# Four pairs of weight tiles of a float32 projection, half of their contraction as seven block products

**Profile.** How to read it: one execution, slowest core, us unless ns; L and a number is a source line. 1 busy time by engine, 2 the same in 40 slices (tenths; PEclk the granted TensorE clock), 3 DMA queues, 4 the chain that set the end, 5 groups by cost and what they waited for, 6 DMA issues and landing times. The chain is left out here.

```text
span 373.5 us, 5659 instructions
## 1 busy us (share of the span) xinstructions
PE 366.1 (98%) x2262; PEld 341.5 (91%) x2262; DVE 269.9 (72%) x354; ACT 204.2 (55%) x354; POOL 115.9 (31%) x62
## 2 busy tenths in 40 slices
PE   7999999999999999999999999999999999999994
PEld 7999889998999999899899998999998889988883
DVE  4998893422347656438646999688389999869986
ACT  6986823752452452456659923964749218470522
POOL 1031770361341220624185053502451673000000
PEclk9999999999999999999999999999999999999999
DMA  8995034521120142413310102612305014030353
GB/s 280 398 408 232 0 115 115 189 93 57 58 91 23 56 120 78 152 57 106 122 58 0 58 0 59 240 44 112 114 1 170 2 56 146 25 118 0 109 199 146
DMA packets 18938, 41.13 MB, mean 110 GB/s; under 512 B 4408, under 2 KB 8800, under 8 KB 18656
## 3 DMA queue, kind: packets, MB, share of 16 engines
q1 hardware_dynamic: 18768, 40.70, 31.4%
q10 hardware_dynamic: 144, 0.08, 0.1%
HBM read 35.90 MB, written 4.87 MB: 109 GB/s over the span
## 5 line engine op out<-in xcount | busy, mean ns | idle before, releaser
L486 PE MATMUL ps<-x_hi,w_hi 128*128 128x344 f32 x450 | 146.4, 325 | 0.0
L486 PE MATMUL ps<-x_hi,w_lo 128*128 128x344 f32 x450 | 143.8, 320 | 0.0
L486 PE MATMUL ps<-x_lo,w_hi 128*128 128x344 f32 x450 | 143.7, 319 | 0.0
L486 PEld LDWEIGHTS ps<-x_hi,w_hi 128*128 128x128 f32 x450 | 84.6, 188 | 3.2 <-issue 3.0
L1228 POOL TENSOR_TENSOR w_lo<-w_stage,w_hi 128x1024 fp32r<-128x1024 f32 x17 | 43.1, 2538 | 135.4 <-ACT w_hi L850 121.0
L486 PEld LDWEIGHTS ps<-x_lo,w_hi 128*128 128x128 f32 x450 | 84.6, 188 | 0.2
L486 PEld LDWEIGHTS ps<-x_hi,w_lo 128*128 128x128 f32 x450 | 84.6, 188 | 0.0
L1352 DVE TENSOR_TENSOR zT<-ps,rstdB 128x344 f32<-128x344 f32 x33 | 16.8, 513 | 34.7 <-PE ps L486 34.6
L850 ACT ACTIVATE w_hi<-w_stage 128x1024 fp32r<-128x1024 f32 x17 | 17.8, 1054 | 21.1 <-PE ps L486 21.1
L926 ACT ACTIVATE probs<-ps,negm 128x256 f32<-128x256 f32 x32 | 14.9, 472 | 11.2 <-DVE negm L1469 10.9
L939 ACT ACTIVATE probsT<-ps 128x512 f32<-128x512 f32 x8 | 4.8, 600 | 25.3 <-PE ps L619 25.3
(11 more groups left out here) (330 smaller groups left out, 795.2 us busy)
## 6 DMA issues: line engine op xcount, KB each, us to landing
w_stage<-in_w_tiles SPq DMA_DIRECT2D x17, 512.0 KB, 3.7
mixT<-in_xT SPq DMA_DIRECT2D x8, 516.0 KB, 8.5
x_ring<-in_x_all SPq DMA_DIRECT2D x6, 512.0 KB, 4.2
o_y<-zT SPq DMA_DIRECT2D x5, 512.0 KB, 2.9
zT<-in_w_mem SPq DMA_DIRECT2D x4, 512.0 KB, 11.9
cache<-in_kc SPq DMA_DIRECT2D x8, 256.0 KB, 3.1
cache<-in_vcT SPq DMA_DIRECT2D x8, 256.0 KB, 3.3
spread<-p_rows SPq DMA_DIRECT2D x16, 128.0 KB, 3.1
```

What stands on the lines that cost most here:

```text
L486: last = pe.matmul(ps[:, bank, 0:GN], w[:, slot, wk], xx[:, k, cols], start=(x == 0 and n == 0), stop=(x == KT - 1 and n == 2))
```

**Old kernel.**

- time, median of 3 runs: 375.35 us (375.26 to 375.56)
- profiled execution: 375.22 us, span 373.5 us
- PE busy: 366.1 us (98%), 2262 matmuls
- VectorE (DVE) busy: 269.9 us (72%)
- ScalarE (ACT) busy: 204.2 us (55%)
- GpSimd (POOL) busy: 115.9 us (31%)
- granted TensorE clock: 0.999

**Computes.**

```python
def mixer_layer(x, mk, mv, ...):                      # x: 1024 prompt rows and 8 sample rows, 1024 wide
    h = rmsnorm(x, g_pre)
    z = h @ w_in                                      # 1024 x 2432, float32: 19 tiles of 128 columns
    u, v, ga, xb, gb, q, gc = split(z)                # tiles in the kernel's order: q gc xb v ga gb u
    out_a = spatial_gate(u, rmsnorm(v), w_s, b_s) * silu(ga)
    xc = causal_conv(xb, conv_buf, w_conv, b_conv)
    out_b = rg_lru(xc, h0, w_a, b_a, w_x, b_x, lam) * silu(gb)
    out_c = cross_attend(q, mk, mv) * silu(gc)        # softmax over 256 memory tokens, 4 heads x 64
    return x + rmsnorm(concat(out_a, out_b, out_c) @ w_out, g_post)
```

**Modification.** Tiles 4 to 11 are taken in pairs. Of the eight steps of the contraction the last four stay as they were; the first four, together with the two tiles and the two halves of the rows, form a 2 by 2 by 2 block product done by seven products instead of eight (Winograd's form), from sums of weight blocks (four per pair, GpSimd) and sums of x blocks (T1 to T4, made once before attention from x loaded a second time in four loads). A chunk of attention now has a stage of half a pair: 42 matmuls in block products and 48 in plain ones, each of 258 rows (SUB), where it had 72 matmuls of 344. Partial results are passed between PSUM banks by one ScalarE copy (seed) and by VectorE copies and adds. The sigmoids of gc move from before attention into its first chunk, and the load of the gate weights from early on to the last chunk. Some semaphores are merged.

```diff
+ATT0, ATT1 = 4, 12
+N_GEMM = N_TILES - (ATT1 - ATT0)
+HALF, SUB = TT // 2, TT // 4
+BLOCKS = 8
...
+        T3, T2, T1, T4 = range(4)
+        t_raw_x = [by_k(t) for t in (mixT[:, 0, :], t_sums[:, TT:2 * TT], zT[:, 9, :], zT[:, 10, :])]
+        t_high_x = [by_k(t) for t in (mixT_r[:, 1, :], t_sums_r[:, 0:TT], x_r[:, 0:TT], x_r[:, TT:2 * TT])]
+        t_low_x = [by_k(t) for t in (mixT_r[:, 0, :], t_sums_r[:, TT:2 * TT], z_r[:, TT:2 * TT], z_r[:, 2 * TT:3 * TT])]
...
+        W1, W7, W6, W2, W5, W4, W3 = range(7)
+        s_high = hq + [more[0], more[1], z_r[:, 512:768]]
+        s_low = lq + [more[2], more[3], z_r[:, 768:1024]]
+        s_from = [a11, lqf[1], lqf[2], a12, a21, a22, a11]
+        Z_OF = {4: 2, 5: 3, 6: 4, 7: 5, 8: 6, 9: 7, 10: 2, 11: 3}
+
+        def banks(s):
+
+            return ((0, 2, 1), (1, 0, 2), (2, 1, 0))[s % 3]
...
+            load_x_half(x_ring[:, 0, :], 0, 0)
+            load_x_half(t_sums[:, TT:2 * TT], 2, 1)
+            load_blocks(0)
+            sp.wait_ge(memsq_done, MT)
+            load_x_half(zT[:, 9, :], 0, 1)
+            sp.wait_ge(rstdp_done, NG)
+            load_x_half(zT[:, 10, :], 2, 0)
+            load_plain(0)
             sp.wait_ge(kv_done, 2)
...
-            def two_chunks(i):
...
-            for i in range(NPAIR):
-                two_chunks(i)
+            def block(bank, n, x, first):
+
+                hi, lo = s_high[n], s_low[n]
+                for k in range(2):
+                    wk = slice(k * P, (k + 1) * P)
+                    for part, (w, xx) in enumerate(((hi, x[0]), (hi, x[1]), (lo, x[0]))):
+                        last = pe.matmul(ps[:, bank, 0:SUB], w[:, wk], xx[:, k, :], start=(first and k == 0 and part == 0),
+                                         stop=(k == 1 and part == 2), skip_group_check=True)
+                return last
+
+            def plain(bank, v, cols):
+
+                for k in range(4):
+                    wk = slice(v * 512 + k * P, v * 512 + (k + 1) * P)
+                    for part, (w, xx) in enumerate(((w_hi, x_hi), (w_hi, x_lo), (w_lo, x_hi))):
+                        last = pe.matmul(ps[:, bank, 0:SUB], w[:, 1, wk], xx[:, 4 + k, cols], start=False,
+                                         stop=(k == 3 and part == 2), skip_group_check=True)
+                return last
+
+            def scores(s):
+
...
+            def stage(s):
+
+                p, u = s // 2, s % 2
+                a, b, sub = at_a(s), at_b(s), slice(u * SUB, (u + 1) * SUB)
+                bx, by, bz = banks(s)
+                xa, xb = ((x_hi[:, k:k + 2, cols], x_lo[:, k:k + 2, cols]) for k, cols in ((0, a), (2, b)))
+                xc = (x_hi[:, 2:4, a], x_lo[:, 2:4, a])
+
+                def sums(t):
+                    return t_high_x[t][:, :, sub], t_low_x[t][:, :, sub]
+
+                scores(s)
+                pe.wait_ge(slow_done, 7 * p + 1)
+                if s == 0:
+                    pe.wait_ge(z_used, 3 * ATT0 - 2)
+                else:
+                    pe.wait_ge(ev_done, 4 * s - 2)
+                block(bx, W1, xa, True).then_inc(pr_done, 1)
+                pe.wait_ge(slow_done, 7 * p + 2)
+                if s == 0:
+                    pe.wait_ge(z_used, 3 * ATT0 - 1)
+                    pe.wait_ge(xlo_done, KT - XG + 1)
+                else:
+                    pe.wait_ge(ev_done, 4 * s)
+                block(bz, W7, sums(T3), True).then_inc(pr_done, 1)
+                pe.wait_ge(slow_done, 7 * p + 3)
+                pe.wait_ge(seed_done, s + 1)
+                if s == 0:
+                    pe.wait_ge(xlo_done, KT - XG + 2)
+                block(by, W6, sums(T2), False).then_inc(pr_done, 1)
+                pe.wait_ge(slow_done, 7 * p + 4)
+                block(bx, W2, xc, False)
+                pe.wait_ge(plow_done, 2 * p + 1)
+                plain(bx, 0, a).then_inc(pr_done, 1)
+                pe.wait_ge(slow_done, 7 * p + 5)
+                if s == 0:
+                    pe.wait_ge(xlo_done, KT - XG + 3)
+                pe.wait_ge(kept_done, 3 * s + 2)
+                block(by, W5, sums(T1), False).then_inc(pr_done, 1)
+                pe.wait_ge(slow_done, 7 * p + 6)
+                if s == 0:
+                    pe.wait_ge(xlo_done, KT - XG + 4)
+                block(bz, W4, sums(T4), False)
+                pe.wait_ge(plow_done, 2 * p + 2)
+                plain(bz, 1, a).then_inc(pr_done, 1)
+                pe.wait_ge(slow_done, 7 * p + 7)
+                pe.wait_ge(kept_done, 3 * s + 3)
+                block(bx, W3, xb, False)
+                for t in range(2):
+                    pe.wait_ge(pn_done, s * 4 + (2 + 2 * t))
+                    if s == 5 and t == 0:
+                        pe.wait_ge(sp_exp, 1)
+                    for n in range(4):
+                        last = pe.transpose(ps[:, 5 + t, n * P:(n + 1) * P],
+                                            probs[:, (4 * t + n) * P:(4 * t + n + 1) * P], ident[:, :])
+                    last.then_inc(pTp_done, 1)
+                plain(bx, 0, b).then_inc(pr_done, 1)
+                plain(by, 1, b).then_inc(pr_done, 1)
+                if u == 1:
+                    pe.wait_ge(pT_done, p * 4 + 4)
+                    if p > 0:
+                        pe.wait_ge(c_done, p)
+                    values()
...
+            def scale_x(to, k0):
+
+                for k in range(2):
+                    act.activation(to[:, k, :], to[:, k, :], ACT.Copy, scale=pc("g_pre", k0 + k)).then_inc(tscale_done, 1)
+
+            s_highs(0, (W1,))
+            act.wait_ge(t_in, 64)
+            scale_x(t_raw_x[T2], 2)
+            scale_x(t_raw_x[T1], 0)
+            scale_x(x_11, 0)
+            scale_x(t_raw_x[T4], 2)
             act.wait_ge(kvp_done, 1)
             act.wait_ge(rstdB_done, 1)
             for mt in range(MT):
                 act.activation(kv[:, mt, :], ps[:, 3 + mt, :], ACT.Copy, scale=rstd[:, mt:mt + 1]).then_inc(kv_done, 1)
+            s_highs(0, (W7, W6, W2))
 
             act.wait_ge(kvp_done, 2)
             act.activation(kT, ps[:, 5, :].rearrange("p (t n) -> p t n", t=2), ACT.Copy,
-                           scale=-HD ** -0.5).then_inc(kT_done, 1)
-            for j in range(2):
-                act.wait_ge(z_used, 3 * (T_GC + j + 1))
-                act.activation(sig_c[j], mixT[:, 6 + j, :], ACT.Sigmoid).then_inc(sig_done, 1)
-
-            def attention(s, u):
-
+                           scale=-HD ** -0.5).then_inc(kv_done, 1)
+            def gate_c_sigmoids():
+
+                for j in range(2):
+                    act.wait_ge(z_used, 3 * (T_GC + j + 1))
+                    act.activation(sig_c[j], mixT[:, 6 + j, :], ACT.Sigmoid).then_inc(sig_done, 1)
+
+            s_highs(0, (W5, W4, W3))
+            for t in (T3, T2, T1):
+                t_highs_x(t)
+            plain_highs(0)
...
+                act.wait_ge(pr_done, BLOCKS * s + 1)
+                if s == 0:
+                    act.wait_ge(z_used, 3 * ATT0)
+                else:
+                    act.wait_ge(ev_done, 4 * s - 1)
+                act.activation(ps[:, by, 0:SUB], ps[:, bx, 0:SUB], ACT.Copy).then_inc(seed_done, 1)
+                if s == 0:
+                    t_highs_x(T4)
...
+                if s == 0:
+                    gate_c_sigmoids()
+                if u == 1 and p < 3:
+                    s_highs(p + 1, (W1, W7, W6, W2, W5, W4))
+                if s == NCH - 1:
+                    split_tile(12)
+                    act.wait_ge(par_in, 32)
+                    act.wait_ge(pr_done, BLOCKS * s + 6)
+                    act.activation(gw_hi[:, :, :], gate_w[:, :, :], ACT.Copy).then_inc(ghi_done, 1)
...
+            def s_sum(p, n):
+
+                to, x, y, op = ((lqf[1], a11, a21, ALU.subtract), (lqf[2], a22, lqf[1], ALU.subtract),
+                                (a21, a21, a22, ALU.add), (a11, a12, lqf[2], ALU.subtract))[n]
+                if n == 0:
+                    pool.wait_ge(w_in[0], 32 * (p + 2))
+                if n < 2:
+                    if p == 0:
+                        pool.wait_ge(z_done, 9)
+                    else:
+                        pool.wait_ge(pr_done, (2 * p - 1) * BLOCKS + 2 + n)
+                if n in (1, 3):
+                    pool.wait_ge(ssum_done, 4 * p + n)
+                pool.tensor_tensor(to, x, y, op).then_inc(ssum_done, 1)
...
+            def early_blocks(p):
+
+                s_sum(p, 0)
+                s_sum(p, 1)
+                s_lows(p, (W1,))
+                s_sum(p, 2)
+                s_sum(p, 3)
+                s_lows(p, (W7, W6, W2, W5, W4))
+
+            def by_rstd(s):
+
+                z = ab(zT[:, Z_OF[ATT0 + s // 2 * 2 + 1], :], s)
+                pool.wait_ge(ev_done, 4 * s + 4)
+                pool.tensor_tensor(z, z, ab(rstdB[:, :], s), ALU.mult).then_inc(rm_done, 1)
+
+            early_blocks(0)
+            s_lows(0, (W3,))
+            pool.wait_ge(tsum_done, 3)
+            pool.wait_ge(tscale_done, 8)
```

(220 more changed lines are left out.)

177 lines of the change are left out of this document (103 added, 74 removed).

**After the run.** The kernel now needs 2.4% more time.

The kernel after the change took 384.49 us (median of 4 runs, 383.62 to 384.98) against 375.46 us for the kernel before: a ratio of 1.0237, 95% interval 1.0216 to 1.0257, 9.0 us slower. Forecast had been 372.8 us, between 370.9 and 375.2.

What follows compares the result with a forecast made beforehand. It took TensorE to bound the kernel in attention and summed -4.5 us saved, +0.5 preparation, +1 late seed copy and +0.5 end to -2.5 us: 372.8 us, between 370.9 and 375.2.

Steps and rivals of the forecast that it cites:

- TensorE bounds the stretch: In attention, TensorE is busy in every slice, so time it saves shortens the kernel and waiting lengthens it.
- the saving of 4.5 us: Eight attention chunks: 90 matmuls at 0.1196 us (10.76 us) replace 72 at 0.157 (11.33 us), saving 4.5 us in all.
- The forecast's rule of 0.44 ns a row and 6.4 ns fixed: Price of any TensorE matmul between two starts, used to take 0.1196 us for 258 rows.
- Preparation before attention: Beside tile 3, VectorE's seven more passes and the chain of sums, highs and lows may end late: 0.5 us allowed.
- The late seed copy of the second chunk: First chunk: ScalarE's two sigmoids and a table load delay the second chunk's seed copy, about 1 us of TensorE waiting.
- The end: Behind the last chunk, three value sums push the first VectorE operand after it: 0 to 1 us.
- The strongest way to the other side: Every chunk waits 0.7 us or more for a hand-over; with the start, 376.5 us; chance of slower 0.13.

**Why the prediction was wrong.**

**The main cause of the measured 9 us.** The change gave TensorE two new waits, 4.0 us in the first chunk of attention (for a chain over GpSimd, VectorE and ScalarE) and 3.5 us behind the last chunk (for a chain over VectorE, a DMA and GpSimd), and behind each the granted clock stood at half, for 5.3 and 3.3 us. The first chunk grew by 6.1 us, the wait and half clock behind the last chunk cost 5.8, and the block products gave 0.44 us back in each of the seven other chunks, 3.05 in all: 8.9 of the 9 us. With both waits taken out, at the price of one subtraction left out, the changed kernel took 373.41 us against 375.3 for the kernel before, 0.9946 (0.9930 to 0.9963).

**That TensorE bounds the stretch, and the saving of 4.5 us.** The mechanism was right: chunks without a wait got shorter by what their matmuls got cheaper. A chunk was forecast to save 0.57 us and saved 0.44 on average, which would be 3.5 us for eight. The price of a matmul of 258 rows had been taken as 0.1196 us and was 0.121 (65 in 7.88 us), and over 90 matmuls that is the missing 0.13 us. The forecast's rule of 0.44 ns a row and 6.4 ns fixed doesn't come out of its two distances (0.231 us at 512 rows, 0.157 at 344), which give about 5 ns fixed.

**Preparation before attention, "I allow 0.5 us": the step that failed most.** The sums of x blocks and their high and low parts must be ready when the first chunk needs them, and were allowed to come 0.5 us late. They cost 4.0 us of wait and some 2.3 us of half clock (24 matmuls at 0.215 us instead of 0.120). The forecast counted VectorE's seven new passes and did not walk the chain across the engines in queue order. GpSimd first made seven low parts of weight sums, six of them at 1.7 us instead of 0.73, then T4, the fourth sum of x blocks, up to 67.4 us; only then could VectorE put the low part of T2 over the raw T2 that T4 is formed from (2.27 us) and take tile 3 out of PSUM, and ScalarE copy the seed, the partial result that the next PSUM bank starts from, at 70.3. With VectorE's order mended alone the wait was still 3.5 us and the kernel took 383.12 us; with T4 also earlier 2.7 us and 381.86; with T4 left out it was gone. A buffer used in place made one preparation wait for another whose result it didn't need.

**The late seed copy of the second chunk, "about 1 us".** ScalarE's two sigmoids of the first chunk were to delay it. It didn't come: they ended at 80.1 us, 5.4 us before the copy was due, the copy ran at 85.58, when its input was ready, and the trace shows no wait of TensorE in the second chunk.

**The end, "0 to 1 us".** Three sums of the sample rows' values had been moved behind the last chunk. The place was right, the size wrong: 3.5 us of wait and, with the half clock, 5.8 us. The forecast counted the 1.9 us of the three moved value sums as work in front of VectorE's next operand. What cost was what they release: value sum 1 frees the buffer into which the values and probabilities of sample row 5 are fetched, and its fetch, product and sum stand in front of the operand for which TensorE waits. With value sums 1 and 2 moved back alone the wait was 0.9 us and the kernel took 380.23 us.

**The strongest way to the other side** was said to be a small wait in every chunk. That rival fell: chunks 2 to 8 kept their saving, in the trace and in every variant. The loss sat in the two transitions, into attention and out of it. The rival's price of 376.5 us was also added wrong: eight times 0.7 us and 0.5 for the start, less the saving of 4.5, give 376.9.

**The half clock was no term of the sum.** With one wait of 4.07 us put into the kernel before, and nothing else, the kernel took 381.24 us, 5.9 us more: behind the wait matmuls of 344 rows stood 0.287 us apart instead of 0.157 for 4.5 us. 344 rows in 0.287 us are one row a cycle at 1.2 GHz, the lower of the clock's two levels. The Trainium skill, "TensorE: Matmul & The Clock Gate", section "What's actually happening", names two states, 1.2 and 2.4 GHz, and says that TensorE's recent activity decides between them; the traces agree, with granted clocks of 0.50 and 1.00 where a stretch lies wholly in one state (only the first matmuls of the variant without the waits stand 0.287 us apart while its rows give 1.00). Waits of 0.9 and 1.3 us in the variants left the matmuls behind them at 0.157 us. Those of 2.7 us and more all had a stretch of half clock behind them, some at once, some up to 2 us after TensorE had gone on.

**Not shown:** how fast a form without these waits that computes everything would be. The variant without waits leaves out one pass of GpSimd over 1032 columns, and a place must be found for it.

**What to carry to other kernels.**

When work moves off a full TensorE onto other engines, walk the first and the last use of the new form operand by operand, in the order of each engine's queue, with the buffers that are overwritten and the fetches that are released; the steady state in between can be right and the transitions still decide. Price a wait of some 4 us on a busy TensorE at about one and a half times its length (here 4.07 us of wait cost 5.9). When the profile names one releaser, ask what else would come late: here the seed copy was done at 70.64 us and the next operand at 69.75, and with the copy mended alone that operand took over.

**What the runs showed of the hardware that was not expected.**

GpSimd and VectorE slowed each other. GpSimd's subtraction of 256 columns took 0.73 us at its fastest and 1.73 at its slowest; its 1032 columns of T4 took 2.40 us while VectorE stood idle, and 3.40 where the first 1.1 us of it ran beside VectorE's low part of T3 and an evacuation followed. VectorE's subtraction of 1032 columns took 1.22 us at 71.3 us of the changed kernel, with GpSimd idle, and 2.27 us at 67.5, beside GpSimd. All instances of one line of GpSimd in the changed kernel (duration in ns: least, median, most):

```profile
L1486 POOL TENSOR_TENSOR z_r<-w_stage,z_r x4: 715/728/1712, 63.4 to 154.2; 128x256 fp32r<-128x256 f32 x4
```

The Trainium skill, "GPSIMD Engine Reference", section "Specifications", says that GpSimd shares its SBUF interfaces with VectorE and that VectorE instructions with two SBUF inputs contend with it; these numbers agree. No run isolated the pair. It would also account for moving T4 earlier having bought less than forecast: T4 then ran beside another subtraction.
